# A layout change in a mixture-of-experts kernel: eight consecutive weight rows on each partition

## The chip, the core and the metric

The kernel runs on one core of a Trainium2 chip. The metric is the time of one execution on the device in microseconds (us), lower is better. The core has engines that run their own instruction streams and wait for each other by semaphores: TensorE (PE in the profile, its weight loads PEld), VectorE (DVE), ScalarE (ACT), GpSimd (POOL) and SyncE (SP), which here only issues DMAs. Sixteen DMA engines move data between memory and the on-chip SBUF, whose 128 partitions are the rows on which the engines work.

## The reference, cut to what matters

Two stacks of layers run over 512 tokens of 1024 channels. The first has two mixture-of-experts layers, and only these are touched. Layer 0 routes 768 tokens (512 and 256 of a context), layer 1 routes 512, each to 2 of 32 experts, all in float32:

```
def expert_block(args):
    xb, e = args
    return (jax.nn.silu(xb @ w_gate[e]) * (xb @ w_up[e])) @ w_down[e]
```

`w_gate[e]` and `w_up[e]` are 1024 x 512 (2 MB each), `w_down[e]` is 512 x 1024 (2 MB). The sums over the 1024 channels of `xb @ w_gate[e]` may be made in any order.

## The kernel before

`moe` runs once per layer: `norm_turn` normalizes the tokens and stores their rows to memory, `route` sorts tokens by expert, `experts` computes the experts, `experts_beyond` is for tokens that do not fit an expert's places (none in this data), `combine` gathers the results.

`experts` goes through all 32 experts in a fixed order of ranks, the three largest first, then by turns a light one and a heavy one. An expert has 1 to 4 groups of 32 tokens, by its rank: 77 groups in layer 0 and 62 in layer 1. For each expert `e`:

- SP loads the weights. Gate and up go to `wgu[e % 3]`, a ring of three buffers (L943, L944), once `gu_sum` says that expert `e - 3` has used it; down goes to `wd[:, e % 2]` (L946), once `y_sum` says that expert `e - 2` is done. SP runs this in order: the gate load of the next expert is issued behind the down load of this one. The loads of experts 0 and 1 and the third gate and up are issued ahead, in `loads` and `load_third` (L719 to L726), beside the normalizing and the routing. Behind expert 31, L949 to L952 load weights for `experts_beyond`, which are waited for in `combine`.
- POOL gathers the token rows of expert `e + 2` from memory into `xs` (L958), as soon as PE has turned the rows of expert `e`.
- PE, in `turn_x`, turns the gathered rows (tokens on partitions) into `xT` (channels on partitions), with eight transposes of 128 channels each (L982). A transpose reads `xs` as the weight load, and a matmul against a small identity writes it to PSUM. DVE and ACT copy it to `xT` (L1071, L1041). Then `gate_up` (L991) multiplies: for each of the eight `k`, `xT[:, e % 2, k, ...]` against `wgu[e % 3][:, :, k, ...]`. So channel `k * 128 + p` must stand on partition `p` in both. DVE and ACT make the hidden rows, `turn_h` (L999) turns them, `down` (L1009) multiplies by the down weights, and ACT stores the result (L1060) from a ring of two buffers.

`gate_src` and `up_src` (L702, L703) are the views of the weights in memory that all these loads read. In them partition `p` holds, for each `k`, row `k * 128 + p` of the expert's matrix: a row is 512 floats, 2 KB, and two rows of one partition lie 256 KB apart in memory.

Of the kernel before, what the change touches and what calls it, by code (L numbers as in the profile page):

```python
# [7 lines left out]
P = 128  # L8
# [8 lines left out]
KD = D // P  # L17
# [10 lines left out]
ROWS = 32  # L28
# [655 lines left out]
def moe(core, layer, nt):  # L684

    nc, ins = core.nc, core.ins
    tl = nt * P
    nb = E + blocks_beyond(nt) + 1
    with ExitStack() as held:
        sb = lambda name, shape, dt=F32: held.enter_context(nc.sbuf_tensor(f"{name}_{layer}", shape, dt))  # L690
        h_rows = nc.dram_tensor(f"h_rows_{layer}", [tl, D], F32, kind="Internal").ap()

        y_rows = core.y_rows
        wgu = [sb(f"w_gate_up{r}", [P, 2, KD, F]) for r in range(2)]
        wd = sb("w_down_ring", [P, 2, KF, D])
        weights = sb("choice_weights", [P, 2, nt])
        index = sb("cell_index", [P, nb], I32)
        home = sb("row_of_choice", [P, 2, nt], U32)
        beyond = sb("blocks_beyond", [P, blocks_beyond(nt) + 2], I32)
        ids = sb("expert_of_rank", [P, E], I32)  # L700
        xb = sb("x_rows_beyond", [ROWS, D])
        gate_src = ins["moe_w_gate"][layer].rearrange("e (k p) f -> e p k f", p=P)  # L702
        up_src = ins["moe_w_up"][layer].rearrange("e (k p) f -> e p k f", p=P)  # L703
        down_src = ins["moe_w_down"][layer].rearrange("e (k p) d -> e p k d", p=P)
        wr = sb("router_w", [P, KD, ROUTER])
        br = sb("router_b", [P, ROUTER])
        gu_in0, gu_in1, gu_in2, down_in, down_in1, router_in, kept0, kept1, kept2, kept3, kept4, next_gu, next_d = held.enter_context(
            signals(nc, "gu_in0 gu_in1 gu_in2 down_in0 down_in1 router_in kept0 kept1 kept2 kept3 kept4 next_gu next_d"))
        gu_in, down_in, kept = [gu_in0, gu_in1, gu_in2], [down_in, down_in1], [kept0, kept1, kept2, kept3, kept4]

        def loads(sp):

            with nc.allow_non_contiguous_dma(reason="router weights: rows of 4 and 32 columns"):
                sp.dma_start(wr[:, :, 0:NG], ins["moe_w_grp"][layer].rearrange("(k p) n -> p k n", p=P)).then_inc(router_in, 16)
                sp.dma_start(wr[:, :, NG:], ins["moe_w_exp"][layer].rearrange("(k p) n -> p k n", p=P)).then_inc(router_in, 16)
                sp.dma_start(br[:, 0:NG], rows(ins["moe_b_grp"], layer * NG, NG)).then_inc(router_in, 16)
                sp.dma_start(br[:, NG:], rows(ins["moe_b_exp"], layer * E, E)).then_inc(router_in, 16)
            for r in range(2):
                sp.dma_start(wgu[r][:, 0, :, :], gate_src[r]).then_inc(gu_in[r], 16)  # L719
                sp.dma_start(wgu[r][:, 1, :, :], up_src[r]).then_inc(gu_in[r], 16)  # L720
                sp.dma_start(wd[:, r, :, :], down_src[r]).then_inc(down_in[r], 16)

        def load_third(sp):

            sp.dma_start(wgu[2][:, 0, :, :], gate_src[2]).then_inc(gu_in[2], 16)
            sp.dma_start(wgu[2][:, 1, :, :], up_src[2]).then_inc(gu_in[2], 16)  # L726

        with nc.sbuf_tensor(f"h_turned_{layer}", [P, KD, tl], F32) as hT:
            norm_turn(core, list(range(nt)), [mod_row(core, layer, t >= NT, 4) for t in range(nt)],
                      [mod_row(core, layer, t >= NT, 3) for t in range(nt)], 1e-6, hT, keep=(h_rows, kept), loads=loads, router=(wr, router_in))  # L730
        wgu.append(sb("w_gate_up2", [P, 2, KD, F]))
        route(core, layer, nt, nb, br, weights, index, home, beyond, ids, load_third)
        experts(core, layer, nt, h_rows, y_rows, index, ids, wgu, wd, gate_src, up_src, down_src, gu_in, down_in, beyond, xb, next_gu, next_d)
        experts_beyond(core, layer, nt, h_rows, y_rows, index, beyond, xb, next_gu, next_d, wgu, wd, gate_src, up_src, down_src)
        combine(core, layer, nt, y_rows, weights, home, next_gu, next_d)
# [163 lines left out]
def experts(core, layer, nt, h_rows, y_rows, index, ids, wgu, wd, gate_src, up_src, down_src, gu_in, down_in, beyond, xb, next_gu, next_d):  # L899

    nc = core.nc
    ps = core.ps
    X_LOW, X_HIGH, GU, H, Y = 0, 1, 2, 5, 6
# [13 lines left out]
    with ExitStack() as held:  # L917
        sb = lambda name, shape, dt=F32: held.enter_context(nc.sbuf_tensor(f"{name}_{layer}", shape, dt))
        xs = sb("x_rows", [P, 2, D])
# [15 lines left out]
        with nc.Block() as block:  # L935
# [35 lines left out]
            @block.tensor  # L971
            def _(pe):
                hold_clock(core, pe, ps[:, Y + 1, :], 5)

                def turn_x(e):
                    n = N[e] * ROWS
                    pe.wait_ge(x_in[e % 2], 16 * (e // 2 + 1))
                    if e:
                        pe.wait_ge(x_low, e)
                        pe.wait_ge(x_high, e)  # L980
                    for k in range(KD):
                        last = pe.transpose(ps[:, X_LOW + k // 4, (k % 4) * n:(k % 4 + 1) * n], xs[0:n, e % 2, k * P:(k + 1) * P], core.c("ident", n)[:, 0:n])  # L982
                    last.then_inc(x_turned, 1)

                def gate_up(e, g):
                    bank, cols = gu_at(g)
                    if before(e, g):
                        pe.wait_ge(h_ready, before(e, g))
                    for k in range(KD):
                        for j in range(QUARTERS):  # L990
                            last = pe.matmul(ps[strip(j), bank, cols].rearrange("p (a c) -> p a c", a=2), xT[:, e % 2, k, strip(g)],  # L991
                                             wgu[e % 3][:, :, k, j * FQ:(j + 1) * FQ], start=k == 0, stop=k == KD - 1)
                    last.then_inc(gu_sum, 1)

                def turn_h(e, g):
                    pe.wait_ge(h_ready, DONE[e] + g + 1)
                    if e or g:
                        pe.wait_ge(hT_ready, DONE[e] + g)
                    pe.transpose(ps[:, H, g * P:(g + 1) * P], h[:, g, :], core.c("ident")).then_inc(h_turned, 1)  # L999

                def down(e, g):
                    pe.wait_ge(hT_ready, DONE[e] + g + 1)
                    if e and g == 0:
                        pe.wait_ge(y_low, e)
                    if g == 2 and HIGHS[e]:
                        pe.wait_ge(y_high, HIGHS[e])
                    for k in range(KF):
                        for j in range(QUARTERS):
                            last = pe.matmul(ps[strip(j), Y + g // 2, (g % 2) * DQ:(g % 2 + 1) * DQ], hT[:, g, strip(k)], wd[:, e % 2, k, j * DQ:(j + 1) * DQ],  # L1009
                                             start=k == 0, stop=k == KF - 1)  # L1010
                    if g == N[e] - 1 or g == 1:
                        last.then_inc(y_sum, 1)

                turn_x(0)
                for e in range(E):
                    pe.wait_ge(x_low, e + 1)
                    pe.wait_ge(x_high, e + 1)
                    pe.wait_ge(gu_in[e % 3], 32 * (e // 3 + 1))
                    gate_up(e, 0)
                    if N[e] > 1:  # L1020
                        gate_up(e, 1)
                    for g in range(2, N[e]):
                        turn_h(e, g - 2)
                        gate_up(e, g)
                    if N[e] > 1:
                        turn_h(e, N[e] - 2)
                    if e + 1 < E:
                        turn_x(e + 1)
                    turn_h(e, N[e] - 1)
                    pe.wait_ge(down_in[e % 2], 16 * (e // 2 + 1))  # L1030
                    for g in range(N[e]):
                        down(e, g)
# [72 lines left out]
def experts_beyond(core, layer, nt, h_rows, y_rows, index, beyond, xb, next_gu, next_d, wgu, wd, gate_src, up_src, down_src):  # L1105

    nc, ps = core.nc, core.ps
    X, GU, H, Y = 0, 1, 2, 3
# [4 lines left out]
    with ExitStack() as held:  # L1113
# [9 lines left out]
        def block_beyond(b):  # L1123
            with signals(nc, "lanes_set x_in gu_here d_here x_turned x_moved gu_sum silu_done h_ready h_turned hT_ready y_sum y_ready y_stored", core.soft) as (
                    lanes_set, x_in, gu_here, d_here, x_turned, x_moved, gu_sum, silu_done, h_ready, h_turned, hT_ready, y_sum, y_ready, y_stored):
                with nc.Block() as block:
# [23 lines left out]
                    @block.tensor  # L1150
                    def _(pe):
                        for k in range(KD):
                            last = pe.transpose(ps[:, X, k * ROWS:(k + 1) * ROWS], xb[:, k * P:(k + 1) * P], core.c("ident", ROWS)[:, 0:ROWS])
                        last.then_inc(x_turned, 1)
                        pe.wait_ge(x_moved, 1)
                        pe.wait_ge(gu_here, 1)
                        for k in range(KD):
                            for j in range(QUARTERS):
                                last = pe.matmul(ps[strip(j), GU, 0:2 * FQ].rearrange("p (a c) -> p a c", a=2), xT[:, k, :],
                                                 wgu[SPARE][:, :, k, j * FQ:(j + 1) * FQ], start=k == 0, stop=k == KD - 1)  # L1160
# [1884 lines left out]
```

## Time and profile before

| | us |
|---|---|
| median of 3 runs | 4134.25 (4133.66 to 4154.12) |
| profiled execution, its own time | 4151.31 |
| its span, first to last instruction | 4149.5 |
| PE busy in it | 3312.8 (80%) |
| DVE, ACT, POOL busy in it | 1194.4, 775.8, 413.3 |

The profile is of one execution. The engines are busy side by side, so the shares do not add up. The two expert stages lie at about 768 to 1340 us (layer 0) and 2802 to 3360 us (layer 1). A busy PE is not PE at its peak, since matmuls are pipelined: a line with 8896 matmuls of 415 ns was busy for 563.7 us only.

### The profile page before, as it was taken

What the parts mean: (1) busy time and instruction counts of PE and PEld (TensorE: products, weight loads), DVE (VectorE), ACT (ScalarE), POOL (GpSimd) and SP (SyncE); (2) the same over time, 40 slices, a digit from 0 to 9 for tenths busy, and PEclk for the clock granted to TensorE, in tenths of its full rate; (3) what the DMA queues carried; (4) which work ended last, traced back from release to release, by engine and by line L of the source; (5) the groups of instructions that cost most, each with busy time, mean ns of one, the idle gap of its engine ahead of it and who ended that gap; (6) DMA issues with size and microseconds to landing.
All of it is one profiled execution on the core that took longest, in us unless ns stands there. A gap on an engine that the chain in (4) does not pass through costs nothing. (4 is left out here: it accounts for less than half of the span.)

```text
span 4149.5 us, 93897 instructions
## 1 busy us (share of the span) xinstructions
PE 3312.8 (80%) x41217; PEld 2035.0 (49%) x41217; DVE 1194.4 (29%) x2875; ACT 775.8 (19%) x1859; POOL 413.3 (10%) x455
## 2 busy tenths in 40 slices
PE   4999997888887199867877877768766738999997
PEld 2345643555444045456666666335433414464564
DVE  2113113311111521044444454541110121052263
ACT  1001001000000101044444443000000011151152
POOL 0000000000000100043333342000000000000000
PEclk7999998899998699989898999679888869999998
DMA  7961113699999521200000001258999963211010
GB/s 276 406 218 60 56 41 132 247 390 379 377 373 363 169 71 49 75 20 11 18 19 18 19 19 51 84 202 308 384 383 379 373 228 97 89 42 63 30 42 26
DMA packets 316762, 683.16 MB, mean 165 GB/s; under 512 B 39469, under 2 KB 80269, under 8 KB 315852
## 3 DMA queue, kind: packets, MB, share of 16 engines
q1 hardware_dynamic: 271012, 588.41, 39.0%
q0 software_dynamic: 15504, 55.74, 3.9%
q10 hardware_dynamic: 29848, 33.05, 2.2%
q8 instruction: 329, 5.39, 0.5%
q14 instruction: 69, 0.57, 0.0%
HBM read 615.54 MB, written 61.61 MB: 163 GB/s over the span
## 5 line engine op out<-in xcount | busy, mean ns | idle before, releaser
L991 PE MATMUL banks<-w_gate_up,x_turned 128*32 128x256 f32 x8896 | 563.7, 415 | 220.2 <-DMA w_gate_up<-in_moe_w_up_dram 218.9
L991 PEld LDWEIGHTS banks<-w_gate_up,x_turned 128*32 128x32 f32 x8896 | 324.1, 120 | 446.2 <-issue 298.0
L1077 DVE TENSOR_TENSOR hidden<-silu_gate,banks 128x128 f32<-128x128 f32 x139 | 39.9, 287 | 782.1 <-ACT silu_gate L1049 782.1
L1009 PE MATMUL banks<-w_down_ring,hidden_turned 128*32 128x256 f32 x4448 | 255.1, 382 | 11.7 <-issue 8.9
L379 PE MATMUL banks<-const_cols 128*128 128x512 f32 (+1 forms) x178 | 92.6, 661 | 179.4 <-PEq L42 179.4
L958 POOL DMA_INDIRECT x_rows<-h_rows,cell_index x64 | 57.7, 902 | 1777.1 <-PE banks L982 972.5
L1049 ACT ACTIVATE silu_gate<-banks 128x128 f32<-128x128 f32 x139 | 38.6, 278 | 885.0 <-PE banks L991 885.0
L1009 PEld LDWEIGHTS banks<-w_down_ring,hidden_turned 128*32 128x32 f32 x4448 | 141.3, 110 | 102.9 <-issue 12.3
L495 PE MATMUL banks<-gmlp_weights,h_turned_gmlp 128*128 128x512 f32 x384 | 177.4, 618 | 13.5 <-DMA gmlp_weights<-in_ga_w_in_dram 13.5
L2245 POOL TENSOR_TENSOR l_quarters<-l_rows,scan_masks 128x256 f32<-128x256 f32 x240 | 146.8, 646 | 253.7 <-ACT l_rows L2159 253.7
L1470 PE MATMUL banks<-mixed,proj_weights 128*128 128x384 f32 x512 | 165.4, 486 | 1.2 <-ACT gate_lora_rest L1405 1.2
L669 PE MATMUL banks<-gmlp_weights,u_channels 128*128 128x512 f32 x384 | 165.1, 592 | 0.8 <-DVE u_channels L635 0.8
L526 PE MATMUL banks<-h_turned_gmlp,gmlp_weights 128*128 128x384 f32 x512 | 165.3, 486 | 0.0
L379 PEld LDWEIGHTS banks<-const_cols 128*128 128x128 f32 x178 | 38.3, 233 | 220.8 <-issue 220.8
L1995 PE MATMUL banks<-inverse_both_ways,step 64*64 64x64 f32 x3072 | 124.5, 233 | 14.8 <-issue 9.9
L1470 PEld LDWEIGHTS banks<-mixed,proj_weights 128*128 128x128 f32 x512 | 97.2, 190 | 69.7 <-DVE mixed L1419 2.1
L526 PEld LDWEIGHTS banks<-h_turned_gmlp,gmlp_weights 128*128 128x128 f32 x512 | 97.2, 190 | 67.6
L1974 PE MATMUL banks<-inverse_both_ways,l_quarters 64*64 64x64 f32 x3072 | 121.0, 231 | 10.1 <-issue 10.1
L495 PEld LDWEIGHTS banks<-gmlp_weights,h_turned_gmlp 128*128 128x128 f32 x384 | 74.1, 198 | 109.2 <-issue 95.4
L1974 PEld LDWEIGHTS banks<-inverse_both_ways,l_quarters 64*64 64x64 f32 x3072 | 106.7, 144 | 34.0 <-issue 33.6
L669 PEld LDWEIGHTS banks<-gmlp_weights,u_channels 128*128 128x128 f32 x384 | 72.9, 190 | 92.3 <-issue 91.4
L1995 PEld LDWEIGHTS banks<-inverse_both_ways,step 64*64 64x64 f32 x3072 | 108.9, 145 | 13.7 <-issue 6.8
(463 smaller groups left out, 5222.5 us busy)
## 6 DMA issues: line engine op xcount, KB each, us to landing
w_gate_up<-in_moe_w_gate_dram SPq DMA_DIRECT2D x66, 2048.0 KB, 20.2
w_gate_up<-in_moe_w_up_dram SPq DMA_DIRECT2D x66, 2048.0 KB, 25.0
w_down_ring<-in_moe_w_down_dram SPq DMA_DIRECT2D x66, 2048.0 KB, 21.1
u_channels<-in_ada_w_dram SPq DMA_DIRECT2D x40, 1024.0 KB, 10.9
gmlp_weights<-in_ga_w_in_dram SPq DMA_DIRECT2D x8, 2048.0 KB, 8.7
ab_weights<-in_ab_w_in_dram SPq DMA_DIRECT2D x6, 2048.0 KB, 8.8
y_rows<-zero_rows POOLq DMA_DIRECT2D x2, 5504.0 KB, 34.8
y_rows<-zero_rows POOLq DMA_DIRECT2D x2, 5376.0 KB, 28.4
```

Source lines behind the costliest of these rows:

```text
L379: pe.matmul(into.rearrange("p (a c) -> p a c", c=P), core.c("ident"), core.c("ident").unsqueeze(1).to_broadcast([P, cols // P, P]), start= ...
L495: last = pe.matmul(core.ps[:, step % 6, :], hT[:, k, t * P:(t + 1) * P], wring[:, i % 2, k, :], start=k == 0, stop=k == KD - 1)
L526: last = pe.matmul(core.ps[:, (step + 2) % 8, 0:TOK], wring[:, i % 2, k, m * P:(m + 1) * P], hT[:, k, half * TOK:(half + 1) * TOK], start= ...
L669: last = pe.matmul(core.ps[:, bank, :], uT[:, rest * KD + k, t * P:(t + 1) * P], wring[:, rest, k, :], start=rest == 0 and k == 0, stop=re ...
L958: pool.indirect_dma_start(xs[0:n, e % 2, :], None, h_rows, bass.IndirectOffsetOnAxis(ap=index[0:n, ORDER[e]:ORDER[e] + 1].bitcast(U32), ax ...
L991: last = pe.matmul(ps[strip(j), bank, cols].rearrange("p (a c) -> p a c", a=2), xT[:, e % 2, k, strip(g)], wgu[e % 3][:, :, k, j * FQ:(j + ...
L1009: last = pe.matmul(ps[strip(j), Y + g // 2, (g % 2) * DQ:(g % 2 + 1) * DQ], hT[:, g, strip(k)], wd[:, e % 2, k, j * DQ:(j + 1) * DQ], star ...
L1077: dve.tensor_tensor(h[:, g, :], sg[:, g, :], gate_part(g, 1), ALU.mult).then_inc(h_ready, 1)
L1470: last = pe.matmul(ps[:, i % 8, 0:HT2], wring[:, n % 2, k, m * P:(m + 1) * P], mix[:, j % 2, k, half * HT2:(half + 1) * HT2], start=k == 0 ...
L1974: last = pe.matmul(sums, factor, x, start=True, stop=True)
L1995: last = pe.matmul(sums(here, 1, other), step, x, start=True, stop=True)
L2245: POOL.mark(pool.tensor_tensor(by_dir(LQ[h][:, n - 1, :, :]), by_dir(L[h][:, :, :]), quarters(n), ALU.mult), by_pool, f"LQ{n}_{h}")
```

## The change

The views of gate and up are cut the other way: partition `p` now holds rows `8 p` to `8 p + 7` of the expert's matrix, which are consecutive in memory, and `k` counts within them. So `k` and `p` now mean channel `8 p + k`, and the turn of the token rows has to bring the same channels onto partition `p`: transpose `k` reads every eighth channel of a row, from channel `k` on, in place of 128 consecutive ones. The same is done for the rows of `experts_beyond`. Down weights, gathers, stores, matmuls, buffers and waits stay as they are.

```
-        gate_src = ins["moe_w_gate"][layer].rearrange("e (k p) f -> e p k f", p=P)
-        up_src = ins["moe_w_up"][layer].rearrange("e (k p) f -> e p k f", p=P)
+        gate_src = ins["moe_w_gate"][layer].rearrange("e (p k) f -> e p k f", p=P)
+        up_src = ins["moe_w_up"][layer].rearrange("e (p k) f -> e p k f", p=P)
         down_src = ins["moe_w_down"][layer].rearrange("e (k p) d -> e p k d", p=P)
...
                     for k in range(KD):
-                        last = pe.transpose(ps[:, X_LOW + k // 4, (k % 4) * n:(k % 4 + 1) * n], xs[0:n, e % 2, k * P:(k + 1) * P], core.c("ident", n)[:, 0:n])
+                        last = pe.transpose(ps[:, X_LOW + k // 4, (k % 4) * n:(k % 4 + 1) * n], xs[0:n, e % 2, :].rearrange("r (c k) -> r k c", k=KD)[:, k, :], core.c("ident", n)[:, 0:n])
                     last.then_inc(x_turned, 1)
...
                         for k in range(KD):
-                            last = pe.transpose(ps[:, X, k * ROWS:(k + 1) * ROWS], xb[:, k * P:(k + 1) * P], core.c("ident", ROWS)[:, 0:ROWS])
+                            last = pe.transpose(ps[:, X, k * ROWS:(k + 1) * ROWS], xb[:, :].rearrange("r (c k) -> r k c", k=KD)[:, k, :], core.c("ident", ROWS)[:, 0:ROWS])
                         last.then_inc(x_turned, 1)
```

No engine gets another number of instructions or another order of them. What differs is the shape of SP's loads. On SP at the start of layer 0's mixture of experts, in `loads` (the router's bias, then gate, up and down of the first expert; a shape is partitions, then runs, then floats in a run):

```order
 L716 DMA router_b<-in_moe_b_grp_dram 128x4
 L717 DMA router_b<-in_moe_b_exp_dram 128x32
-L719 DMA w_gate_up_0<-in_moe_w_gate_dram 128x8x512
-L720 DMA w_gate_up_0<-in_moe_w_up_dram 128x8x512
+L719 DMA w_gate_up_0<-in_moe_w_gate_dram 128x4096
+L720 DMA w_gate_up_0<-in_moe_w_up_dram 128x4096
 L721 DMA w_down_ring<-in_moe_w_down_dram 128x4x1024
```

Nothing moved: eight runs of 512 floats on each partition became one run of 4096, and the down load beside them kept its four runs of 1024. All 66 gate loads and 66 up loads of the kernel read in this way.

## Rows read from the trace of the kernel before

**Rows 1.** The page: busy share of the DMA engines, tenths, 40 slices.
```profile
DMA  7961113699999521200000001258999963211010
```

**Rows 2.** Busy time by stretch, from the middle of each expert stage.
```profile
core 0: us, PE busy (x) PEld busy (x) DVE busy (x) ACT busy (x) POOL busy (x), PEclk, DMA share, GB/s
800.00:1300.00 500.00, 418.14 (x6693) 246.41 (x6689) 64.39 (x186) 35.24 (x105) 25.73 (x29) 0.92 1.04 379
2850.00:3340.00 490.00, 347.12 (x5228) 203.54 (x5232) 55.02 (x160) 27.26 (x86) 24.87 (x28) 0.85 1.04 380
```

**Rows 3.** PE's longest wait (us, times, longest), 787-1345 us, then 2820-3360 us.
```profile
PE banks L991 <- DMA w_gate_up<-in_moe_w_up_dram: 82.2, 16, 8.7
...
PE banks L991 <- DMA w_gate_up<-in_moe_w_up_dram: 136.7, 22, 10.4
```

**Rows 4.** PE in order of time: start, us, line, operation, [idle before <- releaser].
```profile
866.89 9.42 PE L991 MATMUL banks<-w_gate_up,x_turned 128*32 128x256 f32 x128 [6.77 <-DMA w_gate_up<-in_moe_w_up_dram]
...
900.54 7.11 PE L991 MATMUL banks<-w_gate_up,x_turned 128*32 128x256 f32 x128 [0.73 <-DMA w_gate_up<-in_moe_w_up_dram]
...
929.21 1.93 PE L1009 MATMUL banks<-w_down_ring,hidden_turned 128*32 128x256 f32 x32 [0.92 <-issue]
...
1326.38 8.38 PE L991 MATMUL banks<-w_gate_up,x_turned 128*32 128x256 f32 x128 [4.46 <-DMA w_gate_up<-in_moe_w_up_dram]
...
2901.02 9.53 PE L991 MATMUL banks<-w_gate_up,x_turned 128*32 128x256 f32 x128 [7.86 <-DMA w_gate_up<-in_moe_w_up_dram]
...
3346.81 8.51 PE L991 MATMUL banks<-w_gate_up,x_turned 128*32 128x256 f32 x128 [4.45 <-DMA w_gate_up<-in_moe_w_up_dram]
```

**Rows 5.** DMA queues, 800 to 1300 us: packets, MB, share of 16 engines.
```profile
q1 hardware_dynamic: 70924, 170.89, 92.2%
q0 software_dynamic: 2640, 8.91, 5.8%
q10 hardware_dynamic: 10496, 8.92, 5.2%
...
w_down_ring<-in_moe_w_down_dram SPq DMA_DIRECT2D x28, 2048.0 KB, 21.7
w_gate_up<-in_moe_w_gate_dram SPq DMA_DIRECT2D x28, 2048.0 KB, 20.3
w_gate_up<-in_moe_w_up_dram SPq DMA_DIRECT2D x27, 2048.0 KB, 25.9
```

**Rows 6.** DMA queues, 2777 to 2785 us, packets of 2 KB.
```profile
DMA packets 1525, 3.09 MB, mean 386 GB/s; under 512 B 17, under 2 KB 17, under 8 KB 1525
...
q1 hardware_dynamic: 1525, 3.09, 104.9%
```

**Rows 7.** DMA queues, 2616 to 2624 us, packets of 4 KB.
```profile
DMA packets 828, 3.29 MB, mean 412 GB/s; under 512 B 24, under 2 KB 24, under 8 KB 828
...
q1 hardware_dynamic: 828, 3.29, 102.4%
```

**Rows 8.** DMA queues, 3838 to 3840 us, packets of 8 KB.
```profile
DMA packets 87, 0.58 MB, mean 291 GB/s; under 512 B 16, under 2 KB 16, under 8 KB 16
...
q1 hardware_dynamic: 87, 0.58, 69.0%
```

**Rows 9.** Groups of weight loads by line: busy us, mean ns; idle before.
```profile
L526 PEld LDWEIGHTS banks<-h_turned_gmlp,gmlp_weights 128*128 128x128 f32 x512 | 97.2, 190 | 67.6
...
L982 PEld LDWEIGHTS banks<-const_cols,x_rows 64*128 64x128 f32 (+3 forms) x512 | 40.7, 139 | 11.7 <-issue 7.2
...
L791 PEld LDWEIGHTS banks<-token_at,lane_hot 128*128 128x128 f32 x40 | 8.7, 331 | 17.4 <-DVE token_at L881 17.4
```

**Rows 10.** Line 944, the up load: its instruction on SP, ns min/median/max.
```profile
L944 SPq DMA_DIRECT2D w_gate_up<-in_moe_w_up_dram x58: 3475/8281/12083, 789.5 to 3323.9; - x58
```

**Rows 11.** Line 1060, the stores: from issue to landing.
```profile
DMA to landing us min/median/max: 2.1/6.0/11.9
```

**Rows 12.** DMA queues, 840 to 844 us: the instruction queue's one packet.
```profile
q8 instruction: 1, 0.02, 1.7%
```

## The prediction

> **What bounds the kernel now.** I read the slices of the page first. The core's DMA engines stand at 9 for two long stretches, the two expert stages [rows 1]. The table of stretches says so with numbers: over 500 us of the first and 490 us of the second the DMA share is 1.04 (records of neighbouring packets overlap a little, so over 1 is full), 379 and 380 GB/s, with TensorE (PE) busy for 418 and 347 us only [rows 2]. The waits name the releaser: in the first stage PE waits 82.2 us for the up weights, in the second 136.7 us, 218.9 us together [rows 3]. PE's rows in order of time give the pace. Expert 6 is the first whose gate and up weights are waited for (866.89 and 2901.02 us), expert 31 the last (1326.38 and 3346.81 us) [rows 4]. So 25 experts take 459.5 and 445.8 us, **18.38 and 17.83 us each**, and this is the pace at which weights land. While nothing is waited for, PE's own pace is faster: the pair of a 4-group and a 1-group expert from 900.54 to 931.14 us takes 30.6 us [rows 4], against 36.8 us for two loads. Outside the two stages the change touches no work that the end waits for.
>
> What fills the DMA engines is read from the queues of the first stage [rows 5]: 70924 packets on the queue of the sync engine (SP) carry 170.89 MB, 92.2% of 16 engines' time; gathers and stores take the remaining 11%. A gate or up load is 1024 rows of 2 KB, a down load 512 rows of 4 KB: 55 x 1024 + 28 x 512 = 70656, so one packet is one contiguous row.
>
> **The change, part by part.**
>
> *The loads.* Of an expert's 2 MB of gate (and of up) a partition now reads 16 KB in one run instead of eight runs of 2 KB: 128 packets instead of 1024, 8 per DMA engine instead of 64, gate and up together 16 instead of 128. What a packet costs I take from stretches in which nearly all bytes move in packets of one size, 16 engines times the stretch divided by the count (the 4-byte ones, here those under 512 B, taken out):
> - 2 KB: 16 x 8 us / (1525 - 17) = 84.9 ns per packet and engine, 386 GB/s [rows 6]
> - 4 KB: 16 x 8 / (828 - 24) = 159.2 ns, 412 GB/s [rows 7]
> - 8 KB: the stretch is short and not full, so the share counts: 0.69 x 16 x 2 us / (87 - 16) = 311 ns [rows 8]. By the same way, with shares, the 2 KB packet is 89.0 ns and the 4 KB packet 163.0 ns.
>
> With shares the three lie on a line, 74 ns for each 2 KB and 15 ns for the packet as such (89, 163, 311). No packet of 16 KB of this kind is in the trace; on that line it takes 15 + 8 x 74 = 607 ns, and on the line through the first two values 84.9 + 7 x 74.3 = 605 ns. Gate and up per expert and engine: 128 x 84.9 = 10.87 us before, 16 x 605 = 9.68 us after, **1.19 us saved**. The bounds: if 16 KB costs what four packets of 4 KB cost, 16 x 4 x 159.2 = 10.19 us, 0.68 us saved; if the recorded times add without overlap, 128 x 89.0 - 16 x 607 = 1.68 us saved. I take 1.19, because with 1.04 the stage shows the same overlap as the stretch of 2 KB packets (1.049).
>
> A rule of the Trainium skill is weighed here. The trace has 4 KB packets at 412 GB/s and 2 KB packets at 386, 6.7% apart [rows 6, 7]. The page "DMA: Bandwidth & Descriptors", section "Why small descriptors are slow (HBM only)", states about 3 cycles of overhead per packet beside one per 32 bytes. By that the two sizes would be 2.3% apart (67 x 2 against 131 cycles), and going from 128 packets to 16 would save an estimated 3.9% of 10.87 us, 0.43 us, per expert. The trace disagrees, and the measurement decides.
>
> How many loads count: 25 between expert 6 and 31 in each layer. Ahead of expert 6 four more loads are made faster, but they are issued as PE finishes experts 0 to 3, so not all is kept; PE was ready 6.77 and 7.86 us before expert 6's weights came [rows 4], so up to that can be taken. I count half of four, 2 x 1.19 = 2.4 us. Per layer 25 x 1.19 + 2.4 = 32 us, for both **64 us**. The first three experts' loads lie under the router's work and give nothing.
>
> *The turn of the gathered rows* (512 turns, eight per expert). The weight load of a turn now reads every eighth float of a row, 32 bytes apart. No row shows a strided weight load. From below it costs nothing. From above: today it takes 139 ns; other loads of 128 columns take 190 ns, and the slowest group 331 ns [rows 9], so up to 0.19 us more each, 1.5 us per expert. I take 0.05 us each, 0.4 us per expert, since the 190 ns groups are the nearest. The cover is PE's wait: a heavy pair takes 30.6 us, two loads after the change 2 x (18.38 - 1.19) = 34.4 us, so 3.8 us per pair, 0.24 us per turn, are free. Exposed are the six experts ahead of the first wait, and that wait absorbs 6 x 0.4 us too. Cost at my value: nothing; at 1.5 us, some 2 us per layer.
>
> *SP's issue.* An up load holds SP for 8.3 us in the median today, since its many descriptors wait for room [rows 10]; I expect well under 1 us. Nothing is gained by that: what SP waits for next is PE's sums, and the DMA engines had work all the time. But more 16 KB packets stand ahead of others.
>
> *Stores and gathers.* They share the engines, and one packet of theirs may now wait behind 607 ns instead of 85. Eight store packets per group and engine: for 4 groups 32 x (0.607 + 0.05) = 21 us instead of the 6 to 12 us of today [rows 11]. A store's buffer is needed two experts later, after some 34 us, and a gather too is issued two experts ahead. So this costs nothing, but is the thinnest cover after PE's.
>
> *Sum.* The profiled execution took 4151.31 us (span 4149.5), the median of three runs is 4134.25, 0.4% less, with the highest at 4154.12. In the profiled execution's own time: 4151.3 - 64 = 4087 us. On the median's scale: 4134.25 - 64 = **4070 us**.
>
> **The rivals.**
>
> 1. *The gain stops short.* A run of 16 KB could be cut into pieces, or the engines could be near what memory gives: 4 KB packets run at 412 GB/s, and my 605 ns asks for 433 GB/s, which no stretch of some us shows. At 0.68 us per expert, 2 x (25 + 2) x 0.68 = 37 us, 4097 us. For it: no 16 KB row of this kind. Against it: the 8 KB packets fit the line. By the page named above the saving would be 0.43 us, an estimated 23 us and 4111 us.
>
> 2. *No change to speak of.* If a partition's 16 KB in one run read memory less evenly (the 16 engines then read side by side from places 16 KB and its multiples apart, instead of 2 KB), the line would not hold. Each 16 KB packet would need to take over 656 ns to leave less than 20 us (54 x (10.87 - 16 x 0.656) = 20). The 8 KB packets of the trace, with rows that also follow each other in memory, speak against it. 4120 to 4150 us.
>
> 3. *Slower: the strided weight load makes PE the bound.* The place is TensorE's stream at the turn of each expert's rows. The point from which it decides: 30.6 + 16 d = 36.8 us, so d = 0.39 us, a weight load of 0.53 us instead of 0.139, 3.8 times. If the read fetches eight floats for each one that is used, it takes 8 x 139 = 1.11 us, 7.8 us more per expert. The heavy pairs then need 30.6 + 15.6 = 46.2 us, 9.4 more than today, for ten pairs of layer 0; with about 3 us on its other pairs, and about 40 us in layer 1, some 150 us: 4285 us. For it: nothing in the trace has such a read. Against it: the load of 128 columns is only a small part of each expert, and it would have to be almost four times as long. The page "SBUF — State Buffer", section "Door 1: The DMA port swizzle (why `[64,N]` ≈ `[32,N]`)", says that a compute engine's read that goes to a new line of 16 bytes with every element pays for it; every eighth float does so, and no row here shows what it pays.
>
> 4. *Slower: the large packets themselves.* The only 16 KB packets of the trace, of the instruction queue, take 0.017 x 16 x 4 = 1.09 us [rows 12]. At that price gate and up need 17.4 us per expert, 6.6 us more, 350 us in all: 4480 us. Those packets go elsewhere than to a tile, so the 8 KB rows are nearer.
>
> **How the numbers follow.** Forecast 4070 (4040 to 4088 within its bounds): 0.67. Rival 1: 0.18. Rival 2: 0.07. Rival 3: 0.05. Rival 4: 0.03. A measurement of this kernel can tell about 0.5%, 21 us, from no change. Faster by over that: the forecast, rival 1 nearly whole, 0.85; within it 0.07; slower 0.08. The range: the upper saving is 54 x 1.68 = 91 us, 4043; the runs before spread by 20 us to one side, so I put the low end at 4038, and the high end at 4108, which takes in rival 1 at its price by rows.
>
> **What would show each step.** The SP queue should carry 132 x (1024 - 128) = 118272 packets fewer. In the stages the DMA share stays over 1 while the rate rises from 380 to about 405 GB/s; the interval per expert falls to about 17.2 and 16.6 us; PE's wait for up weights falls from 218.9 us by about the time that is saved, to some 155 us [rows 3]. The weight load of a turn shows its new mean in place of 139 ns. Up loads hold SP for less than 1 us. I am wrong if the share falls below 1 in the stages (PE or the issue bounds), if a 16 KB packet is far from 605 ns, or if a weight load of a turn passes 0.5 us.

## The result and the profile after

The changed kernel took 4092.91 us in the median of 4 runs (4086.14 to 4099.39), the kernel before beside it 4140.39 (4 runs, 4133.66 to 4154.12). The ratio is 0.9881, 95% interval 0.9845 to 0.9917: 47.5 us less, where 64 were forecast. The profiled execution took 4087.18 us (span 4085.4). It lies 64 us below the profiled one of before, but only 44 of these are in the two expert stages (below). The one of before took 4151.31 us, 0.3% above its median, so the medians are the measure. The other 20 us are scatter: from expert 31 of layer 0 to expert 0 of layer 1 the profiled executions took 1477 us before and 1458 after, and 1456 with the old loads and the new turn.

The page of the changed kernel, its DMA slices, the SP queue and the costliest group:

```profile
DMA  7962112699999521200000001258999943212010
GB/s 271 406 225 73 57 41 91 246 410 395 391 391 372 172 72 48 78 20 11 19 19 19 19 19 51 85 198 312 403 402 397 392 194 106 78 42 68 26 42 26
...
q1 hardware_dynamic: 152740, 588.41, 37.5%
...
L991 PE MATMUL banks<-w_gate_up,x_turned 128*32 128x256 f32 x8896 | 547.9, 407 | 179.5 <-DMA w_gate_up<-in_moe_w_up_dram 178.2
```

The DMA engines are still at 9 through both stages, as in [rows 1]. PE's wait for up weights fell from 218.9 to 178.2 us, by 40.7. The SP queue carried 271012 packets before, so exactly 118272 fewer.

The stages again, busy time by stretch (columns as in [rows 2]; the second stretch is moved, since the stage now begins earlier):

```profile
800.00:1300.00 500.00, 434.39 (x6987) 268.33 (x6989) 67.66 (x199) 37.25 (x111) 26.25 (x29) 0.94 1.02 397
2800.00:3290.00 490.00, 367.76 (x5510) 223.10 (x5506) 55.74 (x166) 28.06 (x89) 24.89 (x28) 0.87 1.02 399
```

The share stays over 1, the rate rose from 379 and 380 to 397 and 399 GB/s. PE in order of time, experts 6 and 31 of each layer (columns as in [rows 4]):

```profile
862.07 7.11 PE L991 MATMUL banks<-w_gate_up,x_turned 128*32 128x256 f32 x128 [0.35 <-DMA w_gate_up<-in_moe_w_up_dram]
...
1305.68 8.80 PE L991 MATMUL banks<-w_gate_up,x_turned 128*32 128x256 f32 x128 [3.24 <-DMA w_gate_up<-in_moe_w_up_dram]
...
2854.75 7.11 PE L991 MATMUL banks<-w_gate_up,x_turned 128*32 128x256 f32 x128 [0.72 <-DMA w_gate_up<-in_moe_w_up_dram]
...
3284.68 8.80 PE L991 MATMUL banks<-w_gate_up,x_turned 128*32 128x256 f32 x128 [1.98 <-DMA w_gate_up<-in_moe_w_up_dram]
```

25 experts take 443.6 and 429.9 us, **17.74 and 17.20 us each**, 0.64 and 0.63 less than in [rows 4]. That is 16 us per layer. Experts 0 to 6 give 6 more (97.0 to 91.1 us in layer 0, 97.7 to 91.3 in layer 1), so 44 us in all.

The queues over 800 to 1300 us, for [rows 5]:

```profile
q1 hardware_dynamic: 23217, 179.20, 89.8%
q0 software_dynamic: 2640, 8.91, 5.6%
q10 hardware_dynamic: 10861, 9.22, 5.5%
```

In the same time 179.20 MB of weights come in place of 170.89. What a 16 KB packet costs by itself is read where nothing else moves, 2741 to 2747 us:

```profile
DMA packets 173, 2.57 MB, mean 429 GB/s; under 512 B 16, under 2 KB 16, under 8 KB 16
...
q1 hardware_dynamic: 173, 2.57, 100.7%
```

16 x 6 us / (173 - 16) = **611 ns**, and with shares 616 ns; 605 and 607 were forecast from smaller packets. So the price of the packet was right, yet half of the saving is missing.

The lines that should move with it (weight loads of the turn; SP's up load; landing of the gathers, L958, and of the stores, L1060):

```profile
L982 PEld LDWEIGHTS banks<-const_cols,x_rows x512: 180/201/216, 768.9 to 3278.5; 64*128 64x128 f32 x75, 96*128 96x128 f32 x42, 32*128 32x128 f32 x40, 128*128 128x128 f32 x14
...
L944 SPq DMA_DIRECT2D w_gate_up<-in_moe_w_up_dram x58: 376/798/6458, 790.6 to 3250.6; - x58
...
DMA to landing us min/median/max: 2.8/9.1/12.3
...
DMA to landing us min/median/max: 2.0/9.7/19.0
```

The strided weight load takes 201 ns in place of 139, SP's up load 0.8 us in place of 8.3, a store lands in 9.7 us in the median in place of 6.0, a gather in 9.1 in place of 7.2.

### The profile page after: what moved, and what is told of

Read it like the earlier page. It is cut to its first block and busy times, and to the rows that moved or that the text cites. A ratio compares the mean times of both kernels' runs of the same rounds, so it can differ in the third digit from the quotient of the medians.

```text
span 4085.4 us, 93897 instructions
## 1 busy us (share of the span) xinstructions
PE 3314.0 (81%) x41217; PEld 2055.5 (50%) x41217; DVE 1191.6 (29%) x2875; ACT 775.1 (19%) x1859; POOL 413.3 (10%) x455
## 5 line engine op out<-in xcount | busy, mean ns | idle before, releaser
L991 PE MATMUL banks<-w_gate_up,x_turned 128*32 128x256 f32 x8896 | 547.9, 407 | 179.5 <-DMA w_gate_up<-in_moe_w_up_dram 178.2
L958 POOL DMA_INDIRECT x_rows<-h_rows,cell_index x64 | 57.7, 902 | 1731.6 <-PE banks L982 933.5
```

The lines of the kernel that those rows point to most:

```text
L958: pool.indirect_dma_start(xs[0:n, e % 2, :], None, h_rows, bass.IndirectOffsetOnAxis(ap=index[0:n, ORDER[e]:ORDER[e] + 1].bitcast(U32), ax ...
```

## The experiments

The question: where is the other half? The theories, in the order in which they were tried: the strided turn gives some of it back; long runs lose something that grows with their length, or the stage meets a ceiling near 398 GB/s; the company in the engines (stores, gathers) takes it. The measure is the interval per expert, from expert 6 to 31 as above. It is read from one profile of each kernel and repeats within 0.05 us where the loads are alike.

| run | time, us | us per expert, layer 0 | layer 1 |
|---|---|---|---|
| before | 4140.39 | 18.38 | 17.83 |
| changed | 4092.91 | 17.74 | 17.20 |
| new loads, old turn | 4095.06 | 17.73 | 17.20 |
| old loads, new turn | 4139.32 | 18.34 | 17.78 |
| runs of 8 KB | 4087.55 | 17.74 | 17.10 |
| runs of 4 KB | 4099.69 | 17.91 | 17.29 |
| changed / before, no stores | 4073.96 / 4083.21 | 17.15 / 17.85 | 16.75 / 17.40 |
| changed / before, weights alone | 3950.52 / 4022.36 | 15.25 / 16.24 | 15.15 / 16.20 |
| changed / before, no gathers | 4013.49 / 4067.78 | 15.97 / 17.02 | 15.78 / 16.73 |
| changed, plain loads from GpSimd | 4093.48 | 17.65 | 17.14 |
| changed, plain loads from ScalarE | 4113.73 | 18.00 | 17.26 |

The rows from "no stores" on are single runs, so their verdicts rest on the intervals, not on the times.

**One part alone.** The new loads with the old turn:

```
-xs[0:n, e % 2, :].rearrange("r (c k) -> r k c", k=KD)[:, k, :]
+xs[0:n, e % 2, k * P:(k + 1) * P]
```

> Gate and up are loaded in 16 KB runs as in the changed kernel, but the rows are turned as before (128 consecutive channels), so channels and weights do not match: the products are over the wrong channels, the work is the same. The changed kernel needs 17.74 and 17.20 us per expert in the two stages (18.38 and 17.83 before) where the forecast had 17.2 and 16.6. Theory S (sharing: a 16 KB packet takes 615 ns alone but 645 in the company of stores and gathers, 16 x 30 ns = 0.48 us per expert) expects the same intervals as in the changed kernel, 17.7 and 17.2 us, within 0.1, and about 4093 us in all, within 8. Theory T (the strided turn, 201 instead of 139 ns per weight load and some 0.25 us more until its rows are there, gives the rest back) expects 17.2 and 16.7 us and some 20 us less in all, about 4073.

And the new turn with the old loads:

```
-gate_src = ins["moe_w_gate"][layer].rearrange("e (p k) f -> e p k f", p=P)
+gate_src = ins["moe_w_gate"][layer].rearrange("e (k p) f -> e p k f", p=P)
...
```

> The loads are as before (2 KB runs), only the turn of the rows reads every eighth channel: channels and weights do not match, the work is the same. Theory S expects the intervals of the kernel before, 18.38 and 17.83 us within 0.1, and no change in all (within 8 us of before): the turn lies in PE's wait for weights. Theory T expects 0.3 to 0.5 us more per expert and 15 to 25 us more in all. Both expect a weight load of 201 ns in the turn.

The loads alone give a ratio of 0.9879 (0.9849 to 0.9909), all of the gain. The turn alone gives 0.999 (0.9972 to 1.0009), and its weight load takes 202 ns there. So the turn costs nothing that can be measured.

**Shorter runs.** Two runs of four rows (8 KB), and four runs of two rows (4 KB):

```
-gate_src = ins["moe_w_gate"][layer].rearrange("e (p k) f -> e p k f", p=P)
+gate_src = ins["moe_w_gate"][layer].rearrange("e (h p k) f -> e p h k f", h=2, p=P)
...
-xs[0:n, e % 2, :].rearrange("r (c k) -> r k c", k=KD)[:, k, :]
+xs[0:n, e % 2, :].rearrange("r (h c k) -> r h k c", h=2, k=4)[:, k // 4, k % 4, :]
```

> A partition holds two runs of four consecutive rows (8 KB each), the turn reads every fourth channel of a half row; the result is the reference's. 32 packets of 8 KB per expert and engine for gate and up. Alone such a packet takes about 311 ns (307 effective, 9.8 us per expert, against 9.76 for 16 of 16 KB). Theory S expects less loss in company than for 16 KB, so intervals of 17.4 to 17.7 us in layer 0 and 16.9 to 17.2 in layer 1, and a time in all equal to the changed kernel's or up to 15 us lower (4078 to 4093). Theory T expects the changed kernel's intervals, since the stride of 16 bytes still takes a new line for each element.

> A partition holds four runs of two consecutive rows (4 KB each), the turn reads every second channel of a quarter row; the result is the reference's. 64 packets of 4 KB, 159.2 ns each alone: 10.19 us per expert against 10.87 before and 9.76 for 16 KB. If only the packets' own cost counts, 0.68 us less than before: 17.7 and 17.15 us, some 37 us less in all. Theory S: this kernel then stands equal to the changed one (17.74, 17.20) although its packets are dearer alone. If long packets pay nothing in company and the turn is what was lost (T), 17.4 and 16.9 us, since a stride of two floats costs the turn little.

8 KB runs give 0.9877 (0.9847 to 0.9908), 4 KB runs 0.9902 (0.987 to 0.9934). Per expert, 4 KB runs save 0.47 and 0.54 us, where two packets of 2 KB for one of 4 KB promise 10.87 - 64 x 159.2 ns = 0.68 [rows 6, 7]. 8 KB runs save 0.64 and 0.73, 16 KB runs 0.64 and 0.63 where 1.19 was forecast. No theory had expected the 4 KB runs as slow as 17.91 and 17.29 us. So the first doubling gives most of what there is, and the last gives nothing: something grows with the length of the run and eats what the packets save. The gathers hint at it. Their landing, by the line of the gather, first with 4 KB runs, then with 8 KB runs:

```profile
DMA to landing us min/median/max: 2.8/7.4/9.4
```

```profile
DMA to landing us min/median/max: 2.8/7.8/10.1
```

7.2, 7.4, 7.8, 9.1 us for runs of 2, 4, 8 and 16 KB.

**Company taken away.** Stores, gathers, and both, left out of the changed kernel and of the one before. Without stores (the waits for them go too):

```
-for j in range(QUARTERS):
-    act.dma_start(y_blocks[ORDER[e], j][:, 0:N[e], :], ys[strip(j), e % 2, 0:N[e], :]).then_inc(y_stored[e % 2], 16)
```

> The changed kernel, but ScalarE does not store the experts' results (and nothing waits for stores), so the layers add zeros. The stores are 20 packets of 46 ns per expert and engine in layer 0 and 16 in layer 1: 0.9 and 0.7 us. Theory S (a 16 KB packet pays for the company of small packets) expects more than that to go: the mean 16 KB packet falls from 645 towards 615 ns, the intervals from 17.74 and 17.20 us to 16.4-16.6 and 16.1-16.3. Theory U (a ceiling: in the stages the engines move at most 397-399 GB/s whatever the runs, since the kernels with 8 and 16 KB runs both stand there) expects the rate to stay at 398, so 16.9 and 16.6 us, and the mean packet near 645.

> The kernel before without its stores, as the control. Both theories expect the stores' own time to go and no more, since a 2 KB packet takes 89.4 ns in company and 89.0 alone: intervals from 18.38 and 17.83 us to 17.5 and 17.1, a rate near 382 GB/s.

The gain per expert stays at 0.70 and 0.65 us, so the stores are not what takes the rest. Theory S and theory U both missed: the changed kernel took 17.15 and 16.75 us. In both kernels an expert lost only 0.43 to 0.59 us by it, less than the 0.7 to 0.9 that the stores' own packets were priced at. Then also without the gathers of experts 2 to 31 (the first two are read again):

```
-n = N[e] * ROWS
+n = P
...
-gather(e + 2)
...
-pe.wait_ge(x_in[e % 2], 16 * (e // 2 + 1))
+pe.wait_ge(x_in[e % 2], 16)
```

> The changed kernel without stores and with only the first two gathers (128 rows each; later experts work on those rows), so that the weights are alone on the DMA engines. Layer 0 becomes bound by TensorE in part (30.6 us per heavy pair), so layer 1 is read. Theory S expects 16 KB packets of 615 ns and 9.76 + 5.09 us plus some 0.2, about 15.0 us per expert, at some 420 GB/s. Theory U expects 398 GB/s and 15.8 us.

> The kernel before without stores and later gathers, as the control for the weights alone. Both theories expect 10.87 + 5.09 us plus some 0.2 per expert in layer 1, about 16.1 us at 391 GB/s. The difference to the changed kernel in the same state is then 1.1 us per expert for S, the forecast's size, and 0.3 us for U.

The gain rises to 0.98 and 1.05 us. The last pair keeps the stores and leaves out the gathers alone, by the same edit:

> The changed kernel with its stores, but with only the first two gathers (128 rows each; later experts work on those rows, so the sums are over the wrong tokens). Without stores the mean 16 KB packet stayed at 647 to 660 ns, with the weights alone it is 618. Theory G (the gathers are the company that costs) expects 618 to 622 ns here too and, in layer 1, the 15.15 us per expert of the weights alone plus the stores' 0.7: 15.9 us. Theory S as first put (any small packets, stores as well) expects about 635 ns and 16.3 us.

> The kernel before with its stores and only the first two gathers, as the control. Theory G expects 16.20 + 0.7 = 16.9 us per expert in layer 1, and so a gain of the longer runs of 1.0 us or more (0.63 with gathers and stores, 0.65 without stores, 1.05 with the weights alone). Theory S expects 16.9 us too, but a gain near 0.65.

Busy time of 850 to 1250 us, changed and without gathers:

```profile
850.00:1250.00 400.00, 369.06 (x6091) 231.20 (x6087) 58.17 (x169) 31.77 (x94) 0.86 (x1) 0.98 1.02 419
```

and before without gathers:

```profile
850.00:1250.00 400.00, 357.14 (x5813) 218.29 (x5803) 56.70 (x163) 30.83 (x91) 0.87 (x1) 0.95 1.04 394
```

419 against 394 GB/s, where the full kernels have 395 and 379 in that stretch; the gain is 1.05 and 0.95 us per expert. A ceiling of 398 GB/s has fallen. DMA is still what PE waits for there, in the changed kernel's waits of that stretch:

```profile
PE banks L990 <- DMA w_gate_up<-in_moe_w_up_dram: 28.1, 11, 4.8
```

**So the gathers cost most of the difference.** How, the records of the packets show. I parted 400 us of layer 0's stage (850 to 1250 us) by whether a packet of 4 KB on the gathers' queue begins in a microsecond or not:

| loads in runs of | us with gathers, of 400 | GB/s in them | GB/s in the rest | weight packet, ns, with / without |
|---|---|---|---|---|
| 2 KB (before) | 74 | 318 | 393 | 109 / 87.5 |
| 4 KB | 82 | 329 | 409 | 200 / 163 |
| 8 KB | 92 | 334 | 415 | 401 / 314 |
| 16 KB (changed) | 112 | 338 | 418 | 798 / 616 |

The count of microseconds shifts by up to 8 with where the microseconds are cut. Every kernel loses a fifth of its rate, on the mean, while a gather is in flight. With longer runs the same gathers are in flight for longer: 74 us before, 112 after. As shares of the 400 us the loss is 0.185 x (1 - 318/393) = 3.5% before and 0.28 x (1 - 338/418) = 5.4% after. Of 18.38 and 17.74 us that is 0.65 and 0.95 us: 0.30 us more per expert, most of the 0.3 to 0.4 by which the gain without gathers exceeds 0.64. The Trainium skill, "DMA: Bandwidth & Descriptors", section "Queues, rings and completion order", states that each DMA engine takes its queues by turns and drains a whole packet before it switches; a packet there is a group of descriptors, not one row as in the profile. By that a gather waits behind more bytes of weights at each turn when the rows are longer, and is in flight for longer. The landings of the gathers agree, 7.2 to 9.1 us.

**What of a gather costs?** The list of scattered rows, GpSimd's software queue, or any second queue that reads? The same number of rows, read as one plain block, first from GpSimd:

```
-pool.indirect_dma_start(xs[0:n, e % 2, :], None, h_rows, ...)
+pool.dma_start(xs[0:n, e % 2, :], h_rows[0:n, :]).then_inc(x_in[e % 2], 16)
```

> The changed kernel, in which GpSimd fetches for experts 2 to 31 the first rows of the token buffer by a plain load of as many rows (4 KB each, the same number, the same queue q0 and the same moment), in place of the gather of the expert's own rows; so the sums are of other tokens. In the changed kernel the gathers are in flight for about 110 of the 400 us between 850 and 1250 us; in these the total rate is 338 GB/s and a 16 KB packet takes 0.80 us on the mean, against 416 to 419 GB/s and 0.615 us in the rest. Theory I (the list of scattered rows costs): with plain loads the rate no longer falls, an expert takes about 16.7 us in layer 0 and 16.4 us in layer 1 (the 15.97 and 15.78 us without gathers, plus 0.75 and 0.6 us for the rows' bytes at 419 GB/s), about 4040 us. Theory S (the software queue costs, whatever it carries) and theory A (a second queue of 4 KB packets by turns with 16 KB packets costs, whatever issues it): 17.7 and 17.2 us, 16 KB packets at about 0.645 us, about 4085 us.

then from ScalarE's hardware queue, behind `move_x(e + 1)`:

```
-gather(e + 2)
...
+act.dma_start(xs[0:n, e % 2, :], h_rows[0:n, :]).then_inc(x_hw[e % 2], 16)
```

> The changed kernel, in which ScalarE's hardware queue (the one of the stores) fetches for experts 2 to 31 the first rows of the token buffer by a plain load of as many rows (4 KB each), issued when TensorE has turned the rows before; GpSimd gathers for the first two experts alone. So the sums are of other tokens. Theory S (the software queue costs): an expert takes about 16.7 us in layer 0 and 16.4 us in layer 1, 16 KB packets at about 0.616 us and 418 GB/s throughout, about 4040 us. Theory A (any second queue of 4 KB packets by turns with 16 KB packets costs): 17.7 and 17.2 us, the rate falls to about 340 GB/s while these loads are in flight, about 4085 us. Theory I (scattered rows cost) expects the same as S here, and is told apart by the run beside this one.

The stretch of 850 to 1250 us, from GpSimd:

```profile
850.00:1250.00 400.00, 351.75 (x5587) 213.35 (x5582) 53.35 (x156) 29.87 (x88) 11.88 (x23) 0.94 1.02 397
```

and the queues of it from ScalarE:

```profile
DMA packets 28991, 156.02 MB, mean 390 GB/s; under 512 B 2896, under 2 KB 10164, under 8 KB 23171
...
q1 hardware_dynamic: 18116, 140.71, 89.6%
q10 hardware_dynamic: 10823, 14.53, 11.4%
```

397 and 390 GB/s, 17.65 and 18.00 us per expert in layer 0, 17.14 and 17.26 in layer 1: nothing comes back, from either queue. In the microseconds with these loads the rate is 338 GB/s from GpSimd (108 of 400) and 348 from ScalarE (148 of 400). So it is neither the list nor the software queue.

Nor is it any second queue of loads, as theory A has it. The same traces show it, parted by the rows of one gather or load (a row fills one partition). The total rate in GB/s while it is in flight, 820 to 1300 us:

| rows | before | changed | plain loads, GpSimd | plain loads, ScalarE | 16 KB packet in the changed kernel, ns |
|---|---|---|---|---|---|
| 32 | 310 | 325 | 332 | 332 | 837 |
| 64 | 285 | 307 | 304 | 311 | 860 |
| 96 | 304 | 333 | 330 | 327 | 799 |
| 128 | 410 | 419 | 420 | 422 | 612 |

A gather of 128 rows costs no more than its own bytes (three of them in each kernel; a fourth lies ahead of 820 us, where the engines are not yet full throughout), and every one of fewer rows costs (some two dozen). Two stretches of the changed kernel, with a gather of 128 rows (833 to 839 us) and one of 64 (920.5 to 924.5 us), each with 19% of the engines' time on the gathers' queue:

```profile
DMA packets 391, 2.53 MB, mean 421 GB/s; under 512 B 52, under 2 KB 153, under 8 KB 273
...
q0 software_dynamic: 127, 0.46, 19.1%
```

```profile
DMA packets 121, 1.14 MB, mean 285 GB/s; under 512 B 8, under 2 KB 8, under 8 KB 66
...
q0 software_dynamic: 61, 0.24, 19.0%
```

So what costs is a load on a second queue that fills fewer than all 128 partitions, whoever issues it. No run changed the number of rows alone, and why it matters stays open: how many partitions are filled, or how the rows are dealt to the engines. Open too is why the stores, 1 KB packets from 32 partitions to memory, cost nothing (419 GB/s in the changed kernel's microseconds with stores and no gather, 416 with neither).

## Why the prediction was right, and where it was not

- **What bounds the kernel**: right. The share is 1.02 after, and PE's longest wait is still for up weights. The gain is one of bytes per second. That the count of 70656 packets came so near to 70924 was luck: from 800 to 1300 us the queue had 55793 packets of 2 KB, 13824 of 4 KB and 1307 of 4 bytes. That one packet is one contiguous row held.
- **The packet's price**: right in the size, 611 ns by count (605 forecast), 616 by shares (607). The line through 2, 4 and 8 KB held to 16 KB. Rival 4 (1.09 us) fell. So did rival 2 (over 656 ns), though not by much in company: from 850 to 1250 us the mean 16 KB packet took 648 ns.
- **1.19 us per expert: this step missed**, as a size. It measured 0.64 and 0.63. The price was taken from stretches without gathers and multiplied through stages in which a gather is in flight over a quarter of the time. Without gathers the step gives 0.95 to 1.05: by records and shares of that pair (87.6 ns and 1.041 before, 616.4 ns and 1.017 after) 128 x 87.6 / 1.041 - 16 x 616.4 / 1.017 = 1.07 us. So of the missing 0.55 us the gathers account for 0.3 to 0.4 and the packets' price in the stage for 0.12; what is left, up to some 0.1, was not traced.
- **"So this costs nothing, but is the thinnest cover after PE's"**, of stores and gathers: this was the sentence behind the miss. It asked when a gather's buffer is needed, and there it was right: PE's only long wait in the stages is for up weights. It did not ask what a gather, of fewer than 128 rows, does to the packets beside it, nor that it does so for longer when these are longer. The stores did land later (at worst 19.0 us, 21 forecast) and cost nothing.
- **The start of each stage**: 2.4 us forecast, 6 measured. PE's wait ahead of expert 6 (6.77 and 7.86 us in [rows 4]) is nearly gone, 0.35 and 0.72. The faster loads are not all of it. In layer 0, from expert 0 to expert 6, the engines moved 30.87 MB before and 29.52 after, of it 4.33 and 3.37 MB on the queues of the gathers and stores: some of these now come behind expert 6's weights. At 400 GB/s the 1.35 MB are 3.4 us, an estimate. The kernel before gains as much there with the stores left out (90.9 us) or the gathers (90.8). Runs of 4 KB gain 4.8 us (92.2 in place of 97.0). So 2 x (16 + 6) = 44 us came in place of 2 x (29.8 + 2.4) = 64, beside 47.5 by the medians.
- **The turn**: 201 ns against my 190, within 139 to 331, and hidden. Rival 3 (decides at 0.53 us) fell.
- **SP's issue**: right, 0.8 us in the median. **Marks to see**: 118272 packets fewer, share over 1: seen. 397 and 399 GB/s in place of about 405, 17.74 and 17.20 us in place of 17.2 and 16.6, a wait of 178.2 in place of 155: each short by the same missed term.
- **Rival 1** gave 4097 us and lies nearer to the measured 4093 than my 4070. The measured time is also above the forecast's own bound of 4088, so the range held because it took in rival 1. That bound does not follow from the sum: its least saving, 0.68 us, gives 4097, the price of rival 1. But the reasons of rival 1 are not what happened: 16 KB packets run alone at 429 GB/s. The Trainium skill's rule, "DMA: Bandwidth & Descriptors", section "Why small descriptors are slow (HBM only)", by which the saving was estimated at 0.43 us per expert, falls short of what was measured with gathers (0.64) and without (about 1.0).

## What to carry to other kernels

Price a packet in the company that it will keep: part the stage by when another queue is in flight, and compare the rates. Joining runs pays most at the first doubling (0.47 of 0.64 us here), and where another queue loads into fewer than 128 partitions beside it, longer packets keep that queue in flight for longer and give part of the gain back. Whether gathers filled up to 128 rows would pay here was not tried. A strided weight load is cheap enough to pay for a better layout in memory, if TensorE waits anyway.

## What the runs showed of the hardware that was not expected

- A second queue of loads cut the total rate from 418 to 338 GB/s on the mean while it was in flight, and slowed the 16 KB packets from 616 to 798 ns. GpSimd's gathers, GpSimd's plain loads and ScalarE's plain loads did so alike; stores did not. Loads of 32, 64 and 96 rows did it, loads of 128 rows did not (419 GB/s, 612 ns).
- A strided weight load cost 62 to 74 ns more than a contiguous one (139 ns), and not by its stride: every second float and every fourth took 213 ns in the median, every eighth 201. The Trainium skill, "SBUF — State Buffer", section "Door 1: The DMA port swizzle (why `[64,N]` ≈ `[32,N]`)", has reads at full speed where a line of 16 bytes is used at least twice. By that every second float would have been free; here it took the same 213 ns as every fourth.
- SP's instruction for a load of 1024 runs took 8.3 us in the median, for one of 128 runs of the same bytes 0.8 us.
